# The first norm of a decoder layer, applied before or after its projections

### What does this kernel compute?

```python
def rms_norm(x, g):
    xf = x.astype(jnp.float32)
    y = xf * lax.rsqrt(jnp.mean(xf * xf, axis=-1, keepdims=True) + EPS)
    return (y * g.astype(jnp.float32)).astype(x.dtype)

def hybrid_layer(x, p, conv_buf, s0, g_mix, w_in, ...):
    h = rms_norm(x, g_mix)                 # 288 x 2048
    proj = h @ w_in.astype(x.dtype)        # columns: a_u, a_v, q, k, v, z, decay, beta
    ...                                    # two mixers, by heads
    x = x + jnp.concatenate([out_a, out_b], axis=-1) @ w_out.astype(x.dtype)
    h2 = rms_norm(x, g_ffn).reshape(Bn * L, D)
    x = x + hier_moe(h2, ...)              # 32 experts, all weights read
    ...
```

### What does the change do?

The turned tiles of x go to mixT, which is free until the first head ends, multiplied by the gain alone, four features to a PSUM bank, in the order first prompt tile, sample rows, second prompt tile; the loads stand in that order too. The first three pieces (q, k, v) run from mixT, and VectorE empties them from PSUM multiplied by qg, where ScalarE copied them before. The matmuls that make qg stand after the first eight matmuls of the first piece. VectorE then makes hT from mixT and qg in four operations, for the fourth piece and all later ones. The rest of the constants are loaded after the first piece's weights, and the first head's state is loaded after the root mean square is made.

```diff
+FIRST_SCALED = 3
@@ sync
-            for t in range(2):
-                sp.dma_start(x[:, t, :], ...[:, t, :]).then_inc(ld[f"ld_x{t}"], 16)
+            sp.dma_start(x[:, 0, :], x_prompt[:, 0, :]).then_inc(ld["ld_x0"], 16)
             sp.dma_start(x[0:SAMPLE, 2, :], d["x_sample"]...).then_inc(ld["ld_x2"], 16)
-            sp.dma_start(cst[:, P:], d["consts"][:, P:]).then_inc(ld["ld_const"], 16)
+            sp.dma_start(x[:, 1, :], x_prompt[:, 1, :]).then_inc(ld["ld_x1"], 16)
...
             for s in range(PIECES):
                 load_piece(s, piece_col[s])
-            sp.wait_ge(norm["tile_T"], KT)
+                if s == 0:
+                    sp.dma_start(cst[:, P:], d["consts"][:, P:]).then_inc(ld["ld_const"], 16)
+            sp.wait_ge(norm["rstd"], 1)
@@ tensor
+            def x_transposes(t, g, bank):
+                for i in range(4):
+                    k = 4 * g + i
+                    last = tr(ps[:, bank, i * P:(i + 1) * P], x[:, t, k * P:(k + 1) * P], P)
+                last.then_inc(norm["tile_T"], 1)
             pe.wait_ge(ld["ld_x0"], 32)
...
+            for g in range(4):
+                x_transposes(0, g, 2 + g)
+            pe.wait_ge(ld["ld_conv"], 16 * 4)
+            tr(ps[:, 1, 0:96], cwr[:, :], 96)
+            tr(ps[:, 1, 96:96 + 3 * KT], grow[:, :], 3 * KT).then_inc(dec["prep_mm"], 1)
+            pe.wait_ge(ld["ld_x2"], 16)
+            for k in range(KT):
+                last = tr(ps[:, 6, k * SAMPLE:(k + 1) * SAMPLE], x[0:SAMPLE, 2, k * P:(k + 1) * P], SAMPLE)
+            last.then_inc(norm["tile_T"], 1)
+            pe.wait_ge(ld["ld_x1"], 16)
+            for g in range(4):
+                if g:
+                    pe.wait_ge(norm["tile_out_v"], g)
+                x_transposes(1, g, (7, 2, 3, 4)[g])
@@ Projection.go
-                        if self.first and i == 0:
-                            pe.wait_ge(norm["tile_out_v"], k + 1)
-                        last = mm(ps[:, s % 2, 0:TOK], slot(s)[:, k * P:(k + 1) * P], hT[:, k, :], k == 0, k == KT - 1)
+                        rows = hT
+                        if self.first and k % 4 == 0:
+                            if i == 0:
+                                pe.wait_ge(norm["tile_out_v"], 5 + k // 4 + 1)
+                            if i == FIRST_SCALED:
+                                pe.wait_ge(norm["h_out"], k // 4 + 1)
+                        if self.first and i < FIRST_SCALED:
+                            rows = mixT
+                        last = mm(ps[:, s % 2, 0:TOK], slot(s)[:, k * P:(k + 1) * P], rows[:, k, :], k == 0, k == KT - 1)
@@ tensor
-            gemm.go(2 * KT)
+            gemm.go(KT // 2)
+            pe.wait_ge(ld["ld_const"], 16)
+            pe.wait_ge(norm["hnorm"], 3)
+            for t in range(2):
+                mm(ps[:, 5, t * P:(t + 1) * P], C("ones"), T1[:, t, :])
+            mm(ps[:, 5, PROMPT:TOK], C("ones", SAMPLE), T1s[0:SAMPLE, :]).then_inc(dec["prep_mm"], 1)
+            gemm.go(KT // 2 + 2 * KT)
+            pe.wait_ge(norm["h_out"], 4)
             pe.wait_ge(ld["ld_small"], 16 * 4)
...
-            gemm.go(KT)
+            gemm.go(KT // 2)
...
-            gemm.go((AHEAD - 3) * KT)
+            gemm.go(gemm.left())
@@ scalar
-            for s in range(2):
-                piece_out(s, s + 1, None)
...
-            for s in range(2, AHEAD):
+            act.wait_ge(piece_ev, FIRST_SCALED)
+            for s in range(FIRST_SCALED, AHEAD):
                 piece_out(s, s + 1, None)
@@ vector
-            def hidden_out(k):
-                v.wait_ge(norm["tile_T"], k + 1)
-                st(out=hT[:, k, :], in0=ps[:, 2 + k % 6, 0:TOK], scalar=gT[:, 0, k:k + 1], in1=qg, op0=ALU.mult,
-                   op1=ALU.mult).then_inc(norm["tile_out_v"], 1)
+            def x_turned_out(done, t, g, bank):
+                v.wait_ge(norm["tile_T"], done)
+                tt(mixT[:, 4 * g:4 * g + 4, t * P:(t + 1) * P], ps[:, bank, :].rearrange("p (k n) -> p k n", k=4),
+                   gains(4 * g, 4, P), ALU.mult).then_inc(norm["tile_out_v"], 1)
+            def scaled(g):
+                tt(hT[:, 4 * g:4 * g + 4, :], mixT[:, 4 * g:4 * g + 4, :], qg.unsqueeze(1).to_broadcast([P, 4, TOK]),
+                   ALU.mult).then_inc(norm["h_out"], 1)
+            def piece_scaled(s):
+                bank = ps[:, s % 2, :]
+                v.wait_ge(piece_mm, s + 1)
+                tt(raw[:, s, PAD:S_AT], bank[:, 0:PROMPT], qg[:, 0:PROMPT], ALU.mult)
+                tt(raw[:, s, S_AT:RAW].rearrange("p (b c) -> p b c", c=SROW)[:, :, PAD:],
+                   bank[:, PROMPT:TOK].rearrange("p (b c) -> p b c", c=SEQ_LEN),
+                   qg[:, PROMPT:TOK].rearrange("p (b c) -> p b c", c=SEQ_LEN), ALU.mult).then_inc(piece_ev, 1)
...
-            for k in range(KT):
-                hidden_out(k)
+            scaled(0)
+            scaled(1)
+            piece_scaled(0)
+            scaled(2)
+            scaled(3)
+            for s in range(1, FIRST_SCALED):
+                piece_scaled(s)
```

More of the change, by code:

```diff
@@ L317, in trunk @@
         outs = sem("outs")
-        norm = sems("ss_zero", "rstd", "hnorm", "tile_T", "tile_out_v", "tile_out_a")
+        norm = sems("ss_zero", "rstd", "hnorm", "h_out", "tile_T", "tile_out_v", "tile_out_a")
         dec = sems("prep_mm", "prep_v", "prep_a", "abT_r")
@@ L363, in _ @@
             sp.dma_start(cst[:, 0:P], d["consts"][:, 0:P]).then_inc(ld["ld_x0"], 16)
-            for t in range(2):
-                sp.dma_start(x[:, t, :], d["x_prompt"].rearrange("b (t p) n -> p (b t) n", p=P)[:, t, :]
-                             ).then_inc(ld[f"ld_x{t}"], 16)
+            x_prompt = d["x_prompt"].rearrange("b (t p) n -> p (b t) n", p=P)
+            sp.dma_start(x[:, 0, :], x_prompt[:, 0, :]).then_inc(ld["ld_x0"], 16)
             sp.dma_start(x[0:SAMPLE, 2, :], d["x_sample"].rearrange("b l n -> (b l) n")).then_inc(ld["ld_x2"], 16)
-            sp.dma_start(cst[:, P:], d["consts"][:, P:]).then_inc(ld["ld_const"], 16)
+            sp.dma_start(x[:, 1, :], x_prompt[:, 1, :]).then_inc(ld["ld_x1"], 16)
             def load_piece(s, col):
@@ L1064, in rows_turned @@
                         pe.wait_ge(norm["tile_out_a" if k % 2 else "tile_out_v"],
-                                   pe.snap(r * 8 + ((0 if k % 2 else KT) + (k - 4) // 2 + 1)))
+                                   pe.snap(r * 8 + ((0 if k % 2 else 9) + (k - 4) // 2 + 1)))
                     for t, (off, n) in enumerate(TILES):
@@ L1131, in pair @@
                             pe.wait_ge(norm["tile_out_a" if n % 2 else "tile_out_v"],
-                                       snap(r * 8 + ((0 if n % 2 else KT) + 8)))
+                                       snap(r * 8 + ((0 if n % 2 else 9) + 8)))
                         for ex in range(2):
@@ L1495, in rows_out @@
                 for k in (4 * j + 1, 4 * j + 3):
-                    act.wait_ge(norm["tile_T"], act.snap(r * 16 + (16 + k + 1)))
+                    act.wait_ge(norm["tile_T"], act.snap(r * 16 + (9 + k + 1)))
                     f(gx[:, k, :], ps[:, k % 4, 0:TOK], scale=gT[:, 2, k:k + 1]).then_inc(norm["tile_out_a"], 1)
@@ L1608, in seq, with gains @@
                     ch.wait()
-            def hidden_out(k):
-                v.wait_ge(norm["tile_T"], k + 1)
-                st(out=hT[:, k, :], in0=ps[:, 2 + k % 6, 0:TOK], scalar=gT[:, 0, k:k + 1], in1=qg, op0=ALU.mult,
-                   op1=ALU.mult).then_inc(norm["tile_out_v"], 1)
+            def gains(g0, k, n):
+                return gT[:, 0, g0:g0 + k].unsqueeze(2).to_broadcast([P, k, n])
+            def x_turned_out(done, t, g, bank):
[12 more added lines that the diff above has]
+                   qg[:, PROMPT:TOK].rearrange("p (b c) -> p b c", c=SEQ_LEN), ALU.mult).then_inc(piece_ev, 1)
             v.memset(wab[:, :, :], 0.0)
@@ L1634, in _ @@
             v.wait_ge(dec["prep_v"], 1)
-            v.wait_ge(ld["ld_x0"], 32)
+            for g in range(4):
+                x_turned_out(g + 1, 0, g, 2 + g)
+            v.wait_ge(norm["tile_T"], 5)
+            tt(mixT[:, :, PROMPT:TOK], ps[:, 6, :].rearrange("p (k n) -> p k n", k=KT), gains(0, KT, SAMPLE),
+               ALU.mult).then_inc(norm["tile_out_v"], 1)
+            for g in range(4):
+                x_turned_out(5 + g + 1, 1, g, (7, 2, 3, 4)[g])
             v.wait_ge(norm["rstd"], 1)
@@ L1640, in _ @@
             v.wait_ge(dec["prep_mm"], 2)
-            ch(cp(qg, ps[:, 0, 0:TOK]))
+            ch(cp(qg, ps[:, 5, 0:TOK]))
             ch.wait()
-            for k in range(KT):
-                hidden_out(k)
+            v.wait_ge(norm["tile_out_v"], 9)
+            scaled(0)
[5 more added lines that the diff above has]
+                piece_scaled(s)
             v.wait_ge(ld["ld_small"], 16 * 4)
@@ L1986, in rows_out @@
                 for k in (4 * j, 4 * j + 2):
-                    v.wait_ge(norm["tile_T"], v.snap(r * 16 + (16 + k + 1)))
+                    v.wait_ge(norm["tile_T"], v.snap(r * 16 + (9 + k + 1)))
```

### What does the profiler show before the change?

The page is one execution under the profiler, slowest core; times in us unless marked ns, Lnnn a source line. Parts: engine busy times, 40 slices in busy tenths (PEclk is TensorE's granted clock), DMA queues, the critical chain, the costliest instruction groups (busy, mean ns, idle before and its releaser), DMA issues.

```text
span 1873.3 us, 22676 instructions
## 1 busy us (share of the span) xinstructions
PE 1773.0 (95%) x8020; PEld 908.0 (48%) x8020; DVE 541.7 (29%) x1693; ACT 389.4 (21%) x922; POOL 19.5 (1%) x37
## 2 busy tenths in 40 slices
PE   7999999999999999999999999999999999999998
PEld 5777777777766334433333333333333333334333
DVE  2434443443443101233122330323112330224113
ACT  1424523533532112211100111000100111003003
POOL 0000000000000000000000000000000000000000
PEclk9999999999999999999999999999999999999999
DMA  9433542443431832799999999999999999999401
GB/s 263 113 107 93 148 125 79 137 126 100 115 125 46 338 124 111 292 427 427 427 428 427 427 428 426 428 428 427 427 427 427 426 427 426 425 422 368 164 23 51
DMA packets 209630, 522.38 MB, mean 279 GB/s; under 512 B 18800, under 2 KB 139624, under 8 KB 158192
## 3 DMA queue, kind: packets, MB, share of 16 engines
q1 hardware_dynamic: 199328, 516.29, 70.6%
q0 software_dynamic: 2304, 4.86, 0.7%
q10 hardware_dynamic: 7968, 0.83, 0.3%
HBM read 521.58 MB, written 12.28 MB: 285 GB/s over the span
## 4 chain that ended last, share of the span: by engine, by line
PE 74%; DMA 18%; DVE 4%; ACT 2%; issue 1%; SPq 0%; DVEq 0%; ACTq 0%
PE ps L600 71%; DMA ring<-in_w_down_dram 17%; PE ps L603 2%; DVE ring L1717 1%; ACT ring L1230 1%; DVE hb L1840 1%; PE ps L1102 0%; DMA x<-in_x_prompt_dram 0%; DVE ring L1713 0%; ACT hb L1230 0%; SPq L495 0%; DMA pp_rows<-hb 0%; DVE ring L1793 0%; PE ps L756 0%; PE ps L760 0%
## 5 line engine op out<-in xcount | busy, mean ns | idle before, releaser
L600 PE MATMUL ps<-ring,hT 128*64 128x512 f32 x2048 | 456.2, 595 | 24.8 <-DMA ring<-in_w_up_dram 24.8
L600 PE MATMUL ps<-hT,ring 128*128 128x288 f32 x1536 | 408.5, 413 | 0.0
L600 PE MATMUL ps<-ring,mixT 128*64 128x512 f32 (+2 forms) x1408 | 365.4, 598 | 35.6 <-DMA ring<-in_w_down_dram 25.3
L600 PEld LDWEIGHTS ps<-hT,ring 128*128 128x128 f32 x1536 | 282.9, 192 | 71.9 <-issue 1.9
L600 PEld LDWEIGHTS ps<-ring,hT 128*64 128x64 f32 x2048 | 145.8, 137 | 306.6 <-issue 303.8
L600 PEld LDWEIGHTS ps<-ring,mixT 128*64 128x64 f32 (+2 forms) x1408 | 124.7, 144 | 239.9 <-issue 238.0
L600 PE MATMUL ps<-ring,hb 128*128 128x512 f32 (+2 forms) x448 | 140.2, 554 | 0.0
L600 PE MATMUL ps<-mixT,wpT 128*128 128x512 f32 (+1 forms) x384 | 130.1, 601 | 0.0
L600 PEld LDWEIGHTS ps<-ring 128*128 128x128 f32 (+3 forms) x752 | 100.4, 185 | 28.4 <-DVE ring L1794 10.2
L600 PE MATMUL ps<-ring 128*128 128x128 f32 (+5 forms) x752 | 110.8, 279 | 0.6
L1230 ACT ACTIVATE hT<-ps 128x512 f32<-128x512 f32 (+1 forms) x76 | 37.5, 494 | 321.8 <-PE ps L600 236.2
(11 more groups left out here) (249 smaller groups left out, 1056.2 us busy)
## 6 DMA issues: line engine op xcount, KB each, us to landing
ring<-in_w_gate_dram SPq DMA_DIRECT2D x128, 1024.0 KB, 22.4
ring<-in_w_up_dram SPq DMA_DIRECT2D x128, 1024.0 KB, 24.4
ring<-in_w_down_dram SPq DMA_DIRECT2D x128, 1024.0 KB, 21.9
ring<-in_w_in_dram SPq DMA_DIRECT2D x48, 1024.0 KB, 5.5
ring<-in_w_out_dram SPq DMA_DIRECT2D x16, 1024.0 KB, 10.8
ring<-in_w_ple_gate_dram SPq DMA_DIRECT2D x16, 1024.0 KB, 13.3
hb<-in_state_delta_dram SPq DMA_DIRECT2D x8, 512.0 KB, 5.2
out_dram<-hb SPq DMA_DIRECT2D x8, 512.0 KB, 4.0
```

The costliest lines, as they stand in the source:

```text
L600: return pe.matmul(out, lhsT, rhs, start=start, stop=stop)
```

### How fast was the old version?

| what | value |
|---|---|
| median of three runs | 1876.42 us (1876.41 to 1878.44) |
| span of the profiled execution | 1873.3 us |
| TensorE (PE) busy | 1773.0 us, 95% of the span |
| VectorE (DVE) busy | 541.7 us, 29% |
| ScalarE (ACT) busy | 389.4 us, 21% |
| chain that ended last, by engine | PE 74%, DMA 18%, DVE 4%, ACT 2% |
| of it, waits for ring<-in_w_down_dram | 17% |
| moved by DMA | 522.38 MB, mean 279 GB/s |

### What did the forecast say?

TensorE was taken to pace the first 63 us: projecting from about 19.5 instead of 26.48 us, less 1.8 us for moved matmuls, ends the fourth projection some 5.2 us earlier, giving 1871.2 us, range 1868.0 to 1874.6 us.

### Did it help?

Change in run time: -0.62%.

The changed kernel takes 1865.59 us (median of four runs, 1863.78 to 1867.30) against 1877.43 us (1876.41 to 1878.69): a ratio of 0.9938, interval 0.9926 to 0.9951.

The account below looks back on a forecast made before the run.

Parts of the forecast that it names:

- what the forecast calls faster: Whole kernel: a time lower by over 0.2%, given a chance of 0.74; within 0.2% had 0.21, slower 0.05.
- the waits go: TensorE's start: waits of 0.8 us (second x tile), 3.0 us (diagonal) and 1.1 us (first finished tiles) vanish, 4.9 us together.
- the work stays: TensorE's start: the 30 transposes in 8.67 us only move, and weight tiles still take about 8.03 us per 32 matmuls.
- perhaps 0.5 us cheaper: TensorE's start: the 30 transposes, now in fours to a bank, save perhaps 0.5 us together.
- The forecast's two terms: TensorE's start: 4.9 us of removed waits and perhaps 0.5 us of cheaper transposes.
- the first projections lose 2.2 us again: First projections: 64 matmuls take 18.27 us, 2.2 us over twice 8.03, and that slow start was expected again.
- VectorE's new multiplications lie beside the projections: Vector engine near the first projections: its new multiplications run beside the projections, not before them; no size given.
- the gain reaches the end: Heads to experts: they follow in a chain and the weight stream starts earlier, so the some 5.2 us carry through.
- the forecast's way to no gain: Expert stage: its weight stream, 17% of the chain, does not move with its start; time stays at 1876.4 us.

### Why was the prediction wrong?

**The main cause, outright.** TensorE did the same work at the start of the kernel faster. In the two profiled executions that stage shrank by 13.0 us: 9.2 us are shorter work and 3.7 us are waits, which the change was made to remove. Of the 9.2 us, about 5.5 are the clock, at its full level from 10.29 us in place of 31.54, and about 3.2 are the order: tiles of 32 and of 128 rows are no longer turned alternately. Each was tested apart from the waits. With the waits of the kernel before filled by transposes that nobody reads, its order unchanged, the clock rose at 17.53 us and the stage from the matmuls of qg on took 41.6 us in place of 48.1. With the sample rows turned a second time in the changed kernel, it took 1873.19 us when these 16 transposes alternated with those of the second prompt tile and 1866.07 us when they stood in a block: 7.1 us, 4.9 of them in the transposes, for 30 more changes of row count, where the kernel before had 20.

The direction came out as forecast, but the waits alone, 3.7 us, are 0.2% of the time, the very border of what the forecast calls faster. That the kernel is clearly faster comes from terms that the prediction put at next to nothing.

**That the waits go: right, 4.9 us forecast, 3.7 us measured.** The waits for the second tile of x, for the diagonal and for the first finished tiles went. A new one of 1.23 us came: the first projection waits for VectorE to empty the turned tiles.

**That "the work stays" and the transposes get only "perhaps 0.5 us cheaper": this is the step that failed.** The transposes of x fell from 12.30 to 6.57 us, a term of 5.7 us. About 3.2 us of it are the order: the kernel before changed twice between 128 and 32 rows in each of ten feature tiles, 20 changes at the 0.16 us measured. The trace of before had shown it, as 0.33 us of idle weight loading in every tile, and as 0.86 us for a tile whose transposes in blocks, at the same half pace, start 0.213, 0.213 and 0.107 us apart. About 2.0 us are the clock: the second prompt tile was turned at full level in 2.0 us where the first took 3.5 us, and the 16 sample rows' transposes in 1.1 us where half pace takes 1.7. The last 0.5 us are gaps around the first six feature tiles of the kernel before. (The forecast's two terms, 4.9 and 0.5 us, add up to 5.4 us and not to its 5.2; that changes nothing here.)

**That the first projections lose 2.2 us again: wrong.** The prediction saw 4 matmuls in 2 us and 10 later, at a printed clock of 1.00 for both, and so treated the slow start as part of the work. The clock entries of that trace begin only at 31.54 us, and the view prints 1.00 ahead of them. The matmuls before it ran at half pace. In the changed kernel the full level was there at 10.29 us; the four projections take 31.52 us, not 33.93, and the matmuls of qg 0.87, not 1.76. With the 2.0 us of the transposes and 0.2 us of the small parameters the clock makes 5.5 us (2.4 + 0.9 + 2.0 + 0.2). The kernel before with its waits filled, whose clock rose earlier too, gained 6.5 us in the stage from the matmuls of qg on. As a whole it gained only 2.3 us, since the fillers, at half pace, brought the stage on 3.1 us later, and 2.7 us more were lost in its profile to a longer half-level stretch at 553 us.

The Trainium skill, "TensorE: Matmul & The Clock Gate", section "What's actually happening", says that "the default state is throttled, and activity releases the throttle". By that the first matmuls in each trace run at half pace, and the traces agree: a transpose of 128 rows starts 0.213 us after the one before it ahead of the first clock entry, and 0.109 us behind it.

**That VectorE's new multiplications lie beside the projections: right.** Its new operations between 20 and 40 us hold nothing up on TensorE, which after the 1.23 us at 14.90 us waits for VectorE only at 54.26 us, as the kernel before did at 67.38 us (1.89 us each).

**That the gain reaches the end: right, with a loss of its own.** The chain is 13.15 us ahead at the start of the experts and 11.3 us ahead at its end, so the weight stream of the experts did move with its start, and the forecast's way to no gain, a stream that stays where it was, did not happen. Of the loss, 1.3 us are 16 transposes that fell into a half-level stretch of the clock after a wait of 4.31 us for a store: 3.50 us in place of 2.22.

**What stays open.** Why the full level came at 10.3 us in the profile of the change is not shown. It came at 15.99 us with a filled pause ahead of the second tile and at 19.76 us with 16 more transposes in a block, and those kernels' medians are within 1.1 us of the change's; so the early rise, and some of the 5.5 us of clock with it, may belong to the profiled execution, the fastest of its four. How the gain divides between order and clock in other executions was not measured. Nor is it shown that the order of the tiles sets when the level rises: with 16 more transposes in a block, too, it rose only after the projections had begun. A pause of 1.9 us put ahead of the second tile gave 1867.21 us, and the same wait filled with work 1866.67 us; the level had not risen before that pause, so those two runs say nothing of whether idleness there lowers the clock.

### What carries over to other kernels?

Look at what the weight loads of a run of small transposes or matmuls do: an idle gap at each change of row count is time on TensorE, and sorting the tiles by row count takes it away without less work. At the start of a kernel, compare the pace of equal instructions early and late instead of trusting a printed clock of 1.00, and count a slow start as something that the change may move. A wait that a change removes from TensorE's start is worth at most its length (here 4.9 us went and 1.2 us came back), and what is done around it can be worth more.

### What did the runs show of the hardware?

- A change between weight loads of 32 and of 128 rows cost about 0.16 us at half pace, from 48 transposes in 11.92 us in turn and 7.01 us in blocks. At full level, in the kernel before with its waits filled, a feature tile of 128, 128 and 32 rows took 0.543 us against 0.28 us in blocks (0.109, 0.109 and 0.062 us from start to start): 0.13 us a change.
- Transposes alone can be followed by the full level: in the changed kernel TensorE did nothing else between 6.62 us and the rise at 10.29 us, and with a filled pause between 7.13 and 15.99 us. With 16 more transposes in a block it did nothing else between 7.08 and 18.13 us, and the level had not risen. The Trainium skill, "TensorE: Matmul & The Clock Gate", section "Part 4: PE-mode transpose", says that the full level "doesn't engage" for transposes. This trace differs, and the measurement decides: 16 transposes of 128 rows took 3.47 us ahead of the rise and 2.00 us behind it, with no matmul of a projection between.
- The first rise comes at very different times in nearly the same kernels. With tiles in turn it came at 31.54 us in the kernel before and at 26.62 us in the changed one, 5.1 and 3.2 us after the projections had begun; with 16 more transposes in a block at 19.76 us, 1.6 us after; with a filled pause at 15.99 us and in the change at 10.29 us, ahead of them.
